# Stick-breaking attention: one software pipeline over all four head pairs of a query tile

### What does this kernel compute?

```python
def stick_breaking_attention(q, k, v):            # 8 heads of 64, 4096 positions
    ...
    def block(args):                              # 128 queries
        qi, start = args
        z = jnp.einsum('bhqd,bhkd->bhqk', qi, kf) * scale
        mask = kpos[None, :] < qpos[:, None]
        log_beta = jax.nn.log_sigmoid(z)
        log_one_minus = jnp.where(mask, jax.nn.log_sigmoid(-z), 0.0)
        tail = lax.cumsum(log_one_minus, axis=3, reverse=True) - log_one_minus
        w = jnp.where(mask, jnp.exp(log_beta + tail), 0.0)
        return jnp.einsum('bhqk,bhkd->bhqd', w, vf)

def reference(...):
    h = rms_norm(x, g_mix)                        # x: (4, 4096, 1024) f32
    rq, rk, rv, rg, sq, sk, sv = jnp.split(h @ w_in, ..., axis=-1)
    ro = ...                                      # chunkwise retention, 4 heads, gated
    sq, sk = rms_norm(sq, sb_q_g), rms_norm(sk, sb_k_g)    # per head
    so = merge_heads(stick_breaking_attention(sq, sk, sv))
    x = x + concatenate([ro, so]) @ w_out
    x = x + ...                                   # cross-attention to 256 memory rows
    x = x + square(relu(rms_norm(x, g_mlp) @ w_up)) @ w_down
    return x
```

### What does the change do?

The loop over the pairs of a tile becomes one list of (pair, step), walked by one pipeline: A of the next entry and D and E of the entry before it are issued around B and C also where the pair changes. Banks and buffers rotate by the running index `g` in place of `step`. The output evacuation of a pair, and the matmuls that clear banks 6 and 7 for the next one, stand behind E of the pair's last step, which is now inside step 0 of the next pair; the memsets of the running sums (GpSimd) stand before B of that step. The parts A to E are otherwise as before.

```diff
-            for pr in range(4):
+            def geo(pr, step, g):
+                ...
+                return kb, di, n0, n0n, slice(n0, 512), g % 2, step == nsteps - 1, kb < 4, g % 3
...
+            def pair_init(pr):
                 for hh in range(2):
                     mm(bank(6 + hh), negO[:], zeros[:], True, True, ['negO', 'zeros'], [bk(6 + hh)])
+
+            def lacc_init():
+                for hh in range(2):
                     S.add('pool', lambda e, hh=hh: e.memset(Lacc[hh], 0.0), [], [Lkey[hh]])
-                def geo(step):
-                    ...
-                    return kb, di, n0, n0n, slice(n0, 512), step % 2, step == nsteps - 1, kb < 4, step % 3
...
-                stA(0)
-                for i in range(nsteps):
-                    if i + 1 < nsteps:
-                        stA(i + 1)
-                    stB(i)
-                    if i >= 1:
-                        stD(i - 1)
-                    stC(i)
-                    if i >= 1:
-                        stE(i - 1)
-                stD(nsteps - 1)
-                stE(nsteps - 1)
+
+            def pair_evac(pr):
                 cp('act', mixT[0:64, 4 + pr, tcol:tcol + 512], bank(6)[0:64, :], [bk(6)], ['mixT'])
                 cp('dve', mixT[64:128, 4 + pr, tcol:tcol + 512], bank(7)[64:128, :], [bk(7)], ['mixT'])
+
+            FL = [(pr, step) for pr in range(4) for step in range(nsteps)]
+            G = len(FL)
+            pair_init(0)
+            lacc_init()
+            stA(FL[0][0], FL[0][1], 0)
+            for g in range(G):
+                if g + 1 < G:
+                    stA(FL[g + 1][0], FL[g + 1][1], g + 1)
+                if g > 0 and FL[g][1] == 0:
+                    lacc_init()
+                stB(FL[g][0], FL[g][1], g)
+                if g >= 1:
+                    stD(FL[g - 1][0], FL[g - 1][1], g - 1)
+                stC(FL[g][0], FL[g][1], g)
+                if g >= 1:
+                    stE(FL[g - 1][0], FL[g - 1][1], g - 1)
+                    if FL[g - 1][1] == nsteps - 1:
+                        pair_evac(FL[g - 1][0])
+                        pair_init(FL[g][0])
+            stD(FL[G - 1][0], FL[G - 1][1], G - 1)
+            stE(FL[G - 1][0], FL[G - 1][1], G - 1)
+            pair_evac(FL[G - 1][0])
```

More of the change, by code:

```diff
@@ L606, in build_program, with stA @@
             nsteps = 4 * vt + 4
-            for pr in range(4):
+            def geo(pr, step, g):
+                kb = 4 * vt + 3 - step
+                di = kb - 4 * vt
+                n0 = 128 * di if di >= 0 else 0
+                n0n = 128 * (di - 1) if di - 1 >= 0 else 0
+                return kb, di, n0, n0n, slice(n0, 512), g % 2, step == nsteps - 1, kb < 4, g % 3
+            def stA(pr, step, g):
+                kb, di, n0, n0n, cs, par, last, useb, z3 = geo(pr, step, g)
+                for hh in range(2):
+                    pl = slice(64 * hh, 64 * hh + 64)
+                    zb = hh * 3 + z3
+                    mm(bank(zb)[:, cs], skT[pl, pr, kb * 128:(kb + 1) * 128], sqT[pl, pr, cs], True, di < 0,
+                       ['skT', 'sqT'], [bk(zb)])
+                    if di >= 0:
+                        mm(bank(zb)[:, n0:n0 + 128], ident[:], cmask[:], False, True, ['ident', 'cmask'], [bk(zb)])
@@ new lines, in stB @@
+            def stB(pr, step, g):
+                kb, di, n0, n0n, cs, par, last, useb, z3 = geo(pr, step, g)
+                for hh in range(2):
+                    zb = hh * 3 + z3
+                    if useb:
+                        act(Ebuf[hh][:, cs], bank(zb)[:, cs], AF.Exp, [bk(zb), 'dbias'], [Ekey[hh]], bias=dbias[:, 0:1])
+                    else:
+                        act(Ebuf[hh][:, cs], bank(zb)[:, cs], AF.Exp, [bk(zb)], [Ekey[hh]])
+                for hh in range(2):
+                    act(Lb[hh][par][:, cs], Ebuf[hh][:, cs], AF.Ln, [Ekey[hh]], ['L%d%d' % (hh, par)],
+                        bias=1.0)
+                if not last:
+                    csn = slice(n0n, 512)
+                    for hh in range(2):
+                        tt('dve', Lacc[hh][:, cs], Lacc[hh][:, cs], Lb[hh][par][:, cs], ALU.add,
+                           [Lkey[hh], 'L%d%d' % (hh, par)], [Lkey[hh]])
+                    for hh in range(2):
+                        cp('dve', Laccb[hh][par][:, csn], Lacc[hh][:, csn], [Lkey[hh]], ['LA%d%d' % (hh, par)])
@@ new lines, in stC @@
+            def stC(pr, step, g):
+                kb, di, n0, n0n, cs, par, last, useb, z3 = geo(pr, step, g)
+                for hh in range(2):
+                    zb = hh * 3 + z3
+                    mm(bank(zb)[:, cs], negU[:], Lb[hh][par][:, cs], False, True,
+                       ['negU', 'L%d%d' % (hh, par)], [bk(zb)], skip=True)
+                    if step > 0:
+                        mm(bank(zb)[:, cs], negO[:], Laccb[hh][1 - par][:, cs], False, True,
+                           ['negO', 'LA%d%d' % (hh, 1 - par)], [bk(zb)], skip=True)
@@ new lines, in stD @@
+            def stD(pr, step, g):
+                kb, di, n0, n0n, cs, par, last, useb, z3 = geo(pr, step, g)
+                for hh in range(2):
+                    zb = hh * 3 + z3
+                    if useb:
+                        act(wT[hh][par][:, cs], bank(zb)[:, cs], AF.Exp, [bk(zb), 'dbias'], ['w%d%d' % (hh, par)],
+                            bias=dbias[:, 0:1])
+                    else:
+                        act(wT[hh][par][:, cs], bank(zb)[:, cs], AF.Exp, [bk(zb)], ['w%d%d' % (hh, par)])
@@ L608, in build_program, with stE @@
+            def stE(pr, step, g):
+                kb, di, n0, n0n, cs, par, last, useb, z3 = geo(pr, step, g)
+                for hh in range(2):
+                    mm(bank(6 + hh)[:, cs], svv[:, kb, pr * 128:(pr + 1) * 128], wT[hh][par][:, cs], False, True,
+                       ['sv', 'w%d%d' % (hh, par)], [bk(6 + hh)], skip=True)
+            def pair_init(pr):
                 for hh in range(2):
                     mm(bank(6 + hh), negO[:], zeros[:], True, True, ['negO', 'zeros'], [bk(6 + hh)])
+            def lacc_init():
+                for hh in range(2):
```

### What does the profiler show before the change?

The page is one execution under the profiler, slowest core; times in us unless marked ns, Lnnn a source line. Parts: engine busy times, 40 slices in busy tenths (PEclk is TensorE's granted clock), DMA queues, the critical chain, the costliest instruction groups (busy, mean ns, idle before and its releaser), DMA issues.

```text
span 3440.9 us, 36385 instructions; the slowest of 8 cores (3415.8 to 3440.9 us)
## 1 busy us (share of the span) xinstructions
PE 2121.0 (62%) x8963; PEld 903.9 (26%) x9125; DVE 1566.5 (46%) x2826; ACT 1464.1 (43%) x3104; POOL 146.2 (4%) x207
## 2 busy tenths in 40 slices
PE   2245454545665775577755777765555554599999
PEld 1122222222222222222222222222222222244444
DVE  2644445443443554356643666643344434152524
ACT  1121222211651795189951899961111111224242
POOL 1011111110000000000000000000000000000000
PEclk8567766766776897699986999997777776799999
DMA  9101010031000000000000000020000000622222
GB/s 158 39 23 37 19 37 19 25 68 42 7 19 31 1 1 19 31 1 1 1 19 12 1 1 1 1 50 25 25 25 25 25 25 13 161 36 40 36 36 98
DMA packets 40219, 106.11 MB, mean 31 GB/s; under 512 B 4560, under 2 KB 12752, under 8 KB 40016
## 3 DMA queue, kind: packets, MB, share of 16 engines
q0 software_dynamic: 19712, 34.61, 6.3%
q1 hardware_dynamic: 20304, 69.16, 6.0%
HBM read 121.58 MB, written 16.78 MB: 40 GB/s over the span
## 4 chain that ended last, share of the span: by engine, by line
PE 41%; ACT 22%; DVE 19%; issue 12%; DMA 2%; POOL 1%; DVEq 1%; ACTq 1%; POOLq 0%; SPq 0%; another core or an unknown queue 0%
PE ps L234 36%; ACT s_wT L247 6%; ACT s_Lb L247 6%; PE ps L237 5%; DVE s_SCR L250 5%; ACT s_HB L247 3%; DVE s_HB L254 3%; ACT s_SCR L247 3%; DVE s_st L275 2%; DVE s_KV L259 2%; ACT s_st L247 2%; DVE s_KV L250 2%; DVE s_HB L250 2%; DVE s_Laccb L272 1%; ACT s_SCR L270 1%
## 5 line engine op out<-in xcount | busy, mean ns | idle before, releaser
L237 PE MATMUL ps<-s_ident,s_HB 128*128 128x128 bf16 x1376 | 161.6, 285 | 768.9 <-DVE s_HB L254 412.3
L234 PE MATMUL ps<-s_WB,s_FT 128*128 128x512 bf16 x1612 | 542.3, 507 | 9.5 <-issue 8.8
L250 DVE TENSOR_TENSOR s_SCR<-s_SCR,s_Lb 128x512 f32<-128x512 f32 (+3 forms) x608 | 368.9, 646 | 313.9 <-ACT s_Lb L247 312.3
L247 ACT ACTIVATE s_Lb<-s_SCR 128x512 bf16<-128x512 f32 (+3 forms) x640 | 392.4, 730 | 0.1
L234 PE MATMUL ps<-s_Lb,s_negU 128*128 128x512 bf16 (+2 forms) x601 | 231.0, 387 | 194.6 <-ACT s_Lb L247 194.3
L237 PEld LDWEIGHTS ps<-s_ident,s_HB 128*128 128x128 bf16 x1376 | 119.5, 127 | 860.1 <-issue 860.1
L247 ACT ACTIVATE s_SCR<-ps 128x512 f32<-128x512 f32 (+3 forms) x528 | 302.2, 681 | 41.3 <-PE ps L234 39.2
L247 ACT ACTIVATE s_wT<-ps 128x512 bf16<-128x512 f32 (+3 forms) x512 | 288.3, 684 | 0.0
L234 PEld LDWEIGHTS ps<-s_WB,s_FT 128*128 128x128 bf16 x1664 | 206.4, 127 | 294.5 <-issue 218.5
L234 PE MATMUL ps<-s_wT,s_KV 128*128 128x512 bf16 (+3 forms) x629 | 226.3, 376 | 41.4 <-ACT s_wT L247 20.3
L234 PE MATMUL ps<-s_Laccb,s_negO 128*128 128x512 bf16 (+2 forms) x608 | 239.9, 395 | 18.2 <-ACT s_Lb L247 13.2
(11 more groups left out here) (100 smaller groups left out, 2351.1 us busy)
## 6 DMA issues: line engine op xcount, KB each, us to landing
s_XT<-xv SPq DMA_DIRECT2D x72, 512.0 KB, 3.5
s_WB<-w_up POOLq DMA_DIRECT2D x16, 512.0 KB, 7.7
s_WDt<-w_down POOLq DMA_DIRECT2D x16, 512.0 KB, 7.0
s_KV<-w_xkv POOLq DMA_DIRECT2D x8, 512.0 KB, 18.5
s_WB<-w_in POOLq DMA_DIRECT2D x8, 512.0 KB, 41.5
s_KV<-xv SPq DMA_DIRECT2D x8, 512.0 KB, 4.6
out<-s_XT SPq DMA_DIRECT2D x8, 512.0 KB, 2.6
out<-s_KV SPq DMA_DIRECT2D x8, 512.0 KB, 2.7
```

What stands on the lines that cost most here:

```text
L234: S.add('pe', lambda e: e.matmul(out, lhsT, rhs, start=start, stop=stop, skip_group_check=skip), reads, writes)
L237: S.add('pe', lambda e: e.transpose(out, in_, ident[:]), list(reads) + ['ident'], writes)
L247: S.add('act', lambda e: e.activation(out=out, in_=in_, func=func, **kw), reads, writes)
L250: S.add(eng, lambda e: e.tensor_tensor(out=out, in0=in0, in1=in1, op=op), reads, writes)
```

### How fast was the old version?

| | us |
|---|---|
| time, median of two runs (3442.99 and 3491.87) | 3467.43 |
| profiled execution, its own time | 3442.49 |
| its span on the slowest core | 3440.9 |
| spans of the eight cores | 3415.8 to 3440.9 |
| busy on that core: TensorE, VectorE, ScalarE, GpSimd | 2121.0, 1566.5, 1464.1, 146.2 |

### What was expected?

ScalarE was taken to bound the kernel where the change acts; 24 us of seam waits removed less 4 us returned gave net 20 us off 3442, about 3422. The forecast was 3424 us, 3400 to 3465 in 8 of 10 cases.

### Did it help?

The kernel needs nearly the same time, 0.39% less.

The changed kernel takes 0.9961 of the time of the kernel before, 95% interval 0.9944 to 0.9979: 7 to 19 us less, about 13. The plain medians of all runs, 3465.9 us after and 3442.8 before, don't show it, because in more of the runs after the cores of one die ran longer at a lower granted clock; the other runs, the only ones used here, have medians of 3425.2 us (15 runs, one of which, at 3465.9, makes the ratio say less than the medians) and 3441.6 us (16 runs). The prediction's sum was a fall of 20 us, to 3422, and its forecast 3424 us.

The account below looks back on a forecast made before the run.

Parts of the forecast that it names:

- ScalarE bounds, and nothing moves inside a pair: Inside a long pair: ScalarE busy 117.89 us of 120; no activation, cast or matmul added or dropped, so no movement.
- A wait of 2.02 us at each of 12 seams, 24 us: At seams inside a tile: ScalarE idles 1.86 + 0.16 us behind bank 7's clearing; this goes, 12 x 2.0 = 24 us.
- the check on it: Over the last tile: waits sum to 9.6 us; without the longest, 3.7, 5.9 remain, about 2.0 for each of three seams.
- 0.3 us a seam comes back, 4 us in all: At each seam: clearing matmuls now stand ahead of step 2's scores, behind VectorE's 0.69 us evacuation; estimated loss 4 us.
- Net 20 us: Whole kernel: the removed seam wait less what comes back, 0.6% off the profiled 3442, giving about 3422 us.
- What makes the wait go: At a seam: computing the next pair's first scores ahead of the last step removes ScalarE's wait.
- The slower way: At the seam: new waits stall both evacuations and queues behind them 3 us instead of 2, about 3455 us.

### Why was the prediction right?

The main cause of the outcome is the one named. At the seam between two pairs, ScalarE, which bounds the attention, waited for scores that stood in TensorE's order behind the matmul that clears bank 7, which waited for VectorE's evacuation of that bank. Moving the clearing matmuls behind the first scores in the kernel before, with nothing else changed, cut ScalarE's wait at a seam from 1.8 or 2.0 us to 0.38 and the time to 0.9963 of before (0.9950 to 0.9977); the whole change gives 0.9961 (0.9944 to 0.9979). The Trainium skill, in "TensorE: Matmul & The Clock Gate", section "Step-by-step: what each phase is for", says that matmuls stay in program order and only weight loads are pulled ahead. The trace agrees: in the kernel before the first scores started at 2192.97, 0.31 us behind the start of the clearing of bank 7 at 2192.66, and with the clearing moved they started ahead of VectorE's evacuation, so nothing else held them.

```profile
2192.97 0.24 PE L234 MATMUL ps<-s_sqT,s_KV 64*128 64x128 bf16 x1
```

Point by point:

- **ScalarE bounds, and nothing moves inside a pair.** Right. Its busy time on the page is 1464.1 us before and 1465.5 after, and in 120 us of the last tile, with one seam, it went from 117.89 us busy to 119.42. The window of 117.89 us was misnamed, though: it was called the inside of a pair and holds a seam; in the 80 us behind that seam ScalarE was busy 79.88. From the fifth step of each pair to its last the sum over all pairs stayed, 728.1 us before and 728.9 after.
- **A wait of 2.02 us at each of 12 seams, 24 us.** A little high, since it was read from one seam where the clock fell to 0.50 as the scores ran; the check on it, 5.9 us over three seams, held 0.36 us of the entry into the tile. On one core 10 of the 12 seams showed 1.79 us in that place, and the other two 2.02 and 0.16, and 1.85 and 0.16; that is 22.1 us.
- **0.3 us a seam comes back, 4 us in all.** The mechanism was right and the size low. The clearing ahead of the scores of step 2 costs ScalarE 0.41 us, at one seam 0.81, and in places 0.16 more: 6.3 us on one core. Moving the clearing behind those scores took the wait away, and the time to 0.9915 of before (0.9900 to 0.9931).
- **Net 20 us.** The sum of the waits alone was over-sized: ScalarE's wait for scores fell by 16.1 us in the mean of eight cores (39.8 to 23.7). Two terms that the prediction did not have nearly cancel. The attention shrank by 3.5 us more than the wait, which fits TensorE's clock: over eight cores it fell at 44 seams in place of 92, and a seam where it falls takes about 0.6 us longer. Where it held, the change took 1.41 us off a seam, about 17 us for 12, and the wait's fall there is 1.37 of the 1.41. With matmuls added only to keep TensorE busy at the seams of the kernel before, the clock held at 80 of 96 seams, the wait at a seam stayed at 1.79 us, and the attention fell by 3.7 us, 1.9 of them in shorter waits. And the three stretches between the tiles became 3.9 us longer in sum, from a cause that no run here shows. So it is in part luck that the measured 3425.2 lies so near the forecast of 3424. The mean span fell by 17.9 us, the median by 16.4, and the ratio says 7 to 19.
- **What makes the wait go.** The prediction put it down to the scores being computed ahead of the last step. That alone does not do it: with the scores early and the rest of the drain kept, the first wait went, but a wait of 1.02 us behind the same clearing came up one step later, and the time was 0.9971 (0.9958 to 0.9984) of before. Nor is it needed: with the clearing moved alone the wait is 0.38 us. What counts is that the scores that ScalarE needs next do not stand behind the clearing. The two do not add up in the stretch that they act on: the attention fell by 17.2 us with the clearing moved alone, by 19.6 with the whole change, by 29.6 with both. That the time with both, about 29 us less, is near the sum of the single gains (about 13, and 13 to 16) rests on stretches outside the attention.
- **The slower way,** 3 us of new waits at a seam, did not come: the one new wait is 0.41 us at most seams and 0.85 at the worst of 96.

### What carries over to other kernels?

An instruction that waits for another engine's evacuation holds up all that stands behind it on its own engine: before a loop is rebuilt into a longer pipeline, look at whether a cheap clear or init can stand just ahead of its first consumer. Read the wait from all seams of the trace, not from one, and ask at which place in the engine's order it reappears once the first one is gone. What an overlap leaves over is worth a second look: moving the cause of the 0.41 us a seam that was left here took another 10.0 us off the attention, beside the 19.6 of the change itself.

### What did the runs show of the hardware?

The granted clock of TensorE fell from 1.00 (2.4 GHz) to 0.50 (1.2 GHz) about 2 to 5 us behind ScalarE's evacuation at 11 of the 12 seams of one core, and rose again 10 to 13 us behind it. TensorE's busy share does not tell which seams: busy 3.21 of the 4 us behind the evacuation the clock fell, busy 3.23 of 4 with the change it stayed at 1.00, as it did with filler, busy 3.90 of 4. The price was small: 3.7 us for 12 seams with filler, and some 0.6 us for a seam where it fell against one where it held (15.05 and 14.44 us before, 13.60 and 13.03 after), since ScalarE and not TensorE bounds this stretch. The Trainium skill, in "TensorE: Matmul & The Clock Gate", section "Terms", puts the penalty of a lower clock at its time multiplied by the share of the clock that is lost. By that rule, the windows of the 12 seams on one core give an estimate of about 46 us before and 5 us with filler; the measured 3.7 us decides, and in this stretch the rule is far too high.

A wait of ScalarE cost more than its listed length. With the scores there in time, the first exponential of step 2 started 0.11 us before the activation ahead of it ended; with a listed wait of 0.41 us in its place, the seam took 0.62 us longer at the full clock (13.03 against 12.41 us).

Whether the clock links stretches that share no data stays open. The three stretches between the tiles, where the next blocks are projected, were 3.9 us longer in sum with the change and 4.0 us shorter with filler up to the end of a tile; their mean clock over the eight cores was 0.676 before, 0.665 with the change and 0.690 with filler. But with the change and its clearing late the clock was lowest, 0.657, and the stretches were 2.0 us shorter than with the change alone. On one core the stretch behind the second tile, before and then after, was longer at a clock that was no lower:

```profile
core 4: us, PE busy (x) PEld busy (x) DVE busy (x) ACT busy (x) POOL busy (x), PEclk, DMA share, GB/s
1322.06:1467.98 145.92, 75.10 (x272) 31.14 (x277) 50.05 (x69) 28.31 (x76) 0.98 (x2) 0.66 0.09 29
1319.09:1465.55 146.46, 75.58 (x272) 32.18 (x277) 50.07 (x69) 28.54 (x77) 0.98 (x2) 0.67 0.09 29
```

That the clock is what makes these stretches longer was not tried by itself.
